# First stage of a streaming encoder step: order of the norm vectors, memory tiles, weight splits and loads

## The chip, the cores and the metric

The kernel runs on one core of a Trainium2 chip. The metric is device time of one execution in microseconds (us); lower is better. Five engines work in parallel, each through its own instructions in program order: PE (matmul; PEld is its weight load), DVE (vector), ACT (scalar), POOL (GpSimd) and SP (here it only issues transfers). They are held together by semaphores that the kernel writes out by hand: `wait_ge(s, n)` stops one engine, and everything behind it on that engine, until `s` has reached `n`.

## What is computed

One inference step (one layer) of a hybrid encoder: RMSNorm of 1152 tokens (1024 of a prompt, 8 x 16 of running streams), a wide input projection, three branches (mLSTM, a causal convolution, attention into 256 memory tokens), their merge, and a SwiGLU block. The part that the change touches is the beginning:

```python
def mem_kv(mem, g, w):
    kv = rms_norm(mem, g) @ w
    mk, mv = jnp.split(kv, 2, axis=-1)
xn = rms_norm(x, g_mix_pre)
q, k, v, o, ig, fg, glu, xq, gates = jnp.split(xn @ w_in, IN_SPLITS, axis=-1)
```

The memory has 256 rows of 1024, `w` is 1024 x 2048, and of the input projection this stage makes only the eight columns of `ig` and `fg`.

## The kernel before, in words

Every float32 product is made from three products: each operand is split into a rounded part (`hi`) and the rest (`lo`), and hi·hi, hi·lo and lo·hi are summed. For weights ACT makes `w_hi` (`split_hi`, L242 to L247) and POOL then `w_lo = w_raw - w_hi` (`split_lo`, L249 to L252). Raw weights have 4 buffers, split ones 2. A load waits for the `w_lo` of four units earlier; a `w_hi` waits for the matmuls of two units earlier (`w_used`).

The first stage (`sp_norm`, `pool_norm`, `act_norm`, `pe_norm`, `dve_norm`, L306 to L602) normalises 11 tiles of 128 rows: tiles 0 and 1 are the memory, 2 to 9 the prompt, 10 the streams. The way of tile t is:

1. SP loads it (`load_x`, L310; 3 buffers).
2. ACT sums its squares (`square`, L406).
3. DVE makes the variance (`scale`, first line, L539), POOL takes it to the power -1/2 (`rstd`, L372), DVE multiplies the tile by it (`scale`, L543, writes `x_s`).
4. PE transposes it (`turn`, L451) into PSUM.
5. DVE multiplies by the norm's gain, in two halves (`gain`, L551, writes `x_T`).
6. ACT rounds it, in two halves (`hi`, L411).
7. DVE makes the rest (`lo`, L558), which frees `x_T` for the next gain.

Beside that, 16 jobs (`kv_job(j)`, L460 to L479, 12 matmuls of 512 columns each) multiply the memory by the 16 units of its weight. The loops of ACT, POOL, PE and DVE run over j = 0 to 15 and carry one further tile in every two jobs: in the pass of an even j, DVE does `gain(t)`, `scale(t+2)`, `lo(t)` with t = j/2 + 2. On ACT that pass is `hi(t)`, `square(t+2)`, `split_hi(j+2)`, and then `split_hi(j+3)`; on POOL `rstd(t+2)`, `split_lo(j+2)`, `split_lo(j+3)`. The passes with a `square` are those of j = 0 to 12.

The seven norm vectors are loaded by ACT's queue (L398), PE transposes them in one go (L501) after the turns of tiles 0 and 1, and DVE copies them to `cols` (L572), which every `gain` reads. The convolution's history (`hist_in`, 960 KB) and taps (`tap_in`) are loaded for later use.

The stage ends with `gate_part` (L491 to L497): 72 matmuls that make the gate columns from all normalised tiles. It needs `wif_lo` (POOL, L391), both transposed halves of the memory keys (`k_T`, DVE, L568) and the last tiles. Then `end_phase` (L267) holds all engines until all are there, and the large projection begins.

Of the kernel before, what the change touches and what calls it, by code (L numbers as in the profile page):

```python
# [25 lines left out]
P = 128  # L26
# [59 lines left out]
def hybrid_step(nc, a, o):  # L86
    ctx = ExitStack()
    with ctx:
# [212 lines left out]
        def norm_dst(t):  # L301
            if t < 2:
                return mem_hi[:, :, P * t:P * (t + 1)], mem_lo[:, :, P * t:P * (t + 1)]
            return A_hi[:, :, P * (t - 2):P * (t - 1)], A_lo[:, :, P * (t - 2):P * (t - 1)]

        def sp_norm(sp):  # L306
            def load_x(t):
                if t >= 3:
                    sp.wait_ge(x_scaled, t - 2)
                sp.dma_start(x_in[:, t % 3], x_rows[t]).then_inc(x_loaded[t % 3], 16)  # L310

            def load_kv(j):
                if j >= RAW:
                    sp.wait_ge(w_lo_done, j - RAW + 1)
                sp.dma_start(two_rows(w_raw[:, j % RAW]), w_kv_v[:, 2 * (j % 4):2 * (j % 4) + 2, 512 * (j // 4):512 * (j // 4 + 1)]
                             ).then_inc(w_loaded[j % RAW], 16)
            mk, mv = (o[n][0, 0].rearrange("(z m) h d -> m z (h d)", m=P) for n in ("p_mem_k", "p_mem_v"))

            def store_kv(q):
                sp.wait_ge(kv_nat_ready, 2 * (q + 1))  # L320
                sp.dma_start((mk, mv)[q // 2][:, :, 512 * (q % 2):512 * (q % 2 + 1)], kv_nat[:, q]).then_inc(kv_stored, 16)
            load_x(0)
            load_x(1)
            load_kv(0)
            load_kv(1)
            load_x(2)
            load_kv(2)
            load_kv(3)
            sp.dma_start(hist_in, a["state_conv"][0].rearrange("(g b) r c -> (b r) g c", g=2)).then_inc(hist_loaded, 16)
            load_x(3)  # L330
            load_x(4)
            for j in range(NKV):
                if j + RAW < NKV:
                    load_kv(j + RAW)
                else:
                    u = j + RAW
                    load_w(sp, u, u % RAW, w_in_v[:, :, COLS[0][2] + (u - NKV) * P:COLS[0][2] + (u - NKV + 1) * P])
                if j % 2 == 0 and 5 + j // 2 < NX:
                    load_x(5 + j // 2)
                if j == 1:  # L340
                    sp.wait_ge(wif_zero, 1)
                    for g in range(2):
                        sp.dma_start(wif[:, :, 32 * g:32 * g + H], w_in_v[:, :, IF_COL + H * g:IF_COL + H * (g + 1)]).then_inc(wif_loaded, 16)
                if j % 4 == 3 and j > 3:
                    store_kv(j // 4 - 1)
            store_kv(3)
            sp.wait_ge(k_T_ready, 2)
            sp.dma_start(kT_d.rearrange("k p m -> p k m"), k_T[:]).then_inc(kv_stored, 16)
            sp.wait_ge(kv_stored, 16 * 5)

        def pool_norm(pool):
# [33 lines left out]
            for j in range(NKV):  # L385
                if j % 2 == 0 and j // 2 + 4 < NX:
                    rstd(j // 2 + 4)
                split_lo(pool, j + SPLIT, (j + SPLIT) % RAW)
                if j == 14:
                    pool.wait_ge(wif_hi_done, 1)  # L390
                    nc.gpsimd.tensor_tensor(wif_lo[:], wif[:], wif_hi[:].bitcast(F32), ALU.subtract).then_inc(wif_lo_done, 1)  # L391
            steps.wait()

        def act_norm(act):
            st["act"] = Steps(act, act_steps)
            for v, name in enumerate(("norm_mix_pre", "norm_ffn_pre", "mem_norm", "mlstm_head_norm",
                                      "conv_b", "conv_ln_g", "conv_ln_b")):
                act.dma_start(vec_in[v * KT:(v + 1) * KT, :], a[name][0].rearrange("(k p) -> k p", p=P)).then_inc(vec_loaded, 16)  # L398
            act.dma_start(tap_in[:], a["conv_w"][0].rearrange("w (k p) -> (w k) p", p=P)
                          .rearrange("(g r) p -> r g p", g=2)).then_inc(tap_loaded, 16)  # L400

            def square(t):
                act.wait_ge(x_loaded[t % 3], 16 * (t // 3 + 1))
                if t:
                    act.wait_ge(x_sq, t)
                nc.scalar.activation(sq[:], x_in[:, t % 3], ACT.Square, accum_out=x_ss[:, t:t + 1]).then_inc(x_sq, 1)  # L406

            def hi(t):
                for h in range(2):
                    act.wait_ge(x_gained, 2 * t + h + 1)  # L410
                    nc.scalar.copy(norm_dst(t)[0][:, 4 * h:4 * h + 4], x_T[:, t % 2, 4 * h:4 * h + 4]).then_inc(x_hi, 1)  # L411

            def keep_kv(q, z):
                if z == 0:
                    act.wait_ge(kv_half, q + 1)
                else:
                    act.wait_ge(w_used, 4 * q + 4)
                nc.scalar.copy(kv_nat[:, q, z], PS[:, kv_bank(q, z)]).then_inc(kv_nat_ready, 1)
            square(0)
            square(1)  # L420
            split_hi(act, 0, 0, 0)
            split_hi(act, 1, 0, 1)
            square(2)
            hi(0)
            hi(1)
            square(3)
            for j in range(NKV):
                if j % 2 == 0:
                    hi(j // 2 + 2)
                    if j // 2 + 4 < NX:  # L430
                        square(j // 2 + 4)
                if j % 4 == 3:
                    keep_kv(j // 4, 0)
                split_hi(act, j + SPLIT, (j + SPLIT) // RAW, (j + SPLIT) % RAW)
                if j % 4 == 3:
                    keep_kv(j // 4, 1)
                if j == 7:
                    act.wait_ge(wif_loaded, 32)
                    nc.scalar.copy(wif_hi[:], wif[:]).then_inc(wif_hi_done, 1)
            hi(LAST)  # L440

        def pe_norm(pe):
# [17 lines left out]
            def kv_job(j):  # L460
                q, s = j // 4, j % 2
                pe.wait_ge(w_lo_done, j + 1)
                hi_, lo_ = two_rows(w_hi[:, s]), two_rows(w_lo[:, s])
                for z in range(2):
                    if j == 4:
                        pe.wait_ge(hist_copied, z + 1)
                    if j == 8:
                        pe.wait_ge(hist_copied, z + 3)
                    if j == 12:
                        pe.wait_ge(kv_nat_ready, z + 3)  # L470
                    for k in range(2):
                        m = 2 * (j % 4) + k
                        tok_ = slice(P * z, P * (z + 1))
                        for n, (m_, w_) in enumerate(((mem_hi, hi_), (mem_hi, lo_), (mem_lo, hi_))):
                            last = nc.tensor.matmul(PS[:, kv_bank(q, z)], m_[:, m, tok_], w_[:, k], start=m == 0 and n == 0,
                                                    stop=m == KT - 1 and n == 2)
                    if z == 0 and j % 4 == 3:
                        last.then_inc(kv_half, 1)
                last.then_inc(w_used, 1)  # L479
# [11 lines left out]
            def gate_part(c):  # L491
                pe.wait_ge(x_lo, 3 * c + 5)
                for k in range(KT):
                    for n, (w_, m_) in enumerate(((wif_hi, A_hi), (wif_hi, A_lo), (wif_lo, A_hi))):
                        last = nc.tensor.matmul(PS[:, 5 + c, 0:TC], w_[:, k], m_[:, k, TC * c:TC * (c + 1)],  # L495
                                                start=k == 0 and n == 0, stop=k == KT - 1 and n == 2)
                return last  # L497
            turn(0)
            turn(1)
            pe.wait_ge(vec_loaded, 7 * 16)  # L500
            nc.tensor.transpose(PS[:, 7, 0:7 * KT], vec_in[:], ident[0:7 * KT, 0:7 * KT]).then_inc(vec_T, 1)  # L501
            pe.wait_ge(x_lo, 2)
            for j in range(NKV):
                if j % 2 == 0:
                    turn(j // 2 + 2)
                if j == 2:
                    pe.wait_ge(hist_loaded, 16)
# [3 lines left out]
                if j == 6:  # L511
                    pe.wait_ge(kv_nat_ready, 2)
                    hist_turn(2, 4)
                    hist_turn(3, 5)
                kv_job(j)
                if j == 12:
                    k_turn(0)
                if j == 14:
# [14 lines left out]
        def dve_norm(dve):  # L533
# [21 lines left out]
            def lo(t):  # L555
                d_hi, d_lo = norm_dst(t)
                dve.wait_ge(x_hi, 2 * t + 2)
                nc.vector.tensor_tensor(d_lo, x_T[:, t % 2], d_hi.bitcast(F32), ALU.subtract).then_inc(x_lo, 1)  # L558
# [7 lines left out]
            def k_copy(h):  # L566
                dve.wait_ge(k_turned, h + 1)
                nc.vector.tensor_copy(k_T[:, 4 * h:4 * h + 4].rearrange("p (b k) m -> p b (k m)", b=2), PS[:, 4:6]).then_inc(k_T_ready, 1)  # L568
            scale(0)
            scale(1)  # L570
            dve.wait_ge(vec_T, 1)
            nc.vector.tensor_copy(cols[:].rearrange("p v k -> p (v k)"), PS[:, 7, 0:7 * KT]).then_inc(vec_copied, 1)  # L572
            dve.wait_ge(vec_copied, 1)
            gain(0)
            gain(1)
            lo(0)
            scale(2)
            lo(1)
            scale(3)
            for j in range(0, NKV, 2):  # L580
                t = j // 2 + 2
# [1807 lines left out]
```

## Time and profile before

| what | value |
|---|---|
| median of 3 runs | 2695.86 us (2695.54 to 2695.89) |
| the profiled execution | 2698.78 us |
| its span (first to last instruction) | 2697.0 us |
| PE busy | 2627.1 us, 97% of the span |
| DVE busy | 1093.2 us, 41% |
| ACT busy | 623.6 us, 23% |
| POOL busy | 639.4 us, 24% |
| first stage (to the first matmul of the projection) | 103.37 us |

The span and every row of the trace belong to the profiled execution. Busy shares are means over stages with different limits; a single stage is read from its timeline, one engine at a time, and from what ended each idle time. A row of a timeline gives start, duration, engine, line, operation, result and operands, form, and in brackets the idle time before it with what ended it. Neighbouring instructions of one kind are merged (x2 is two of them).

### The profile page before, as it was taken

The numbers are of one execution on the slowest core, as the hardware profiler recorded it, in microseconds if no ns is written. First come the engines' busy times: TensorE is split into PE (matmuls) and PEld (weight loads), VectorE is DVE, ScalarE is ACT, GpSimd is POOL, SyncE is SP. The second block draws the span as 40 slices with busy tenths as digits, with TensorE's granted clock in tenths as the row PEclk, the third lists the DMA queues.
The fourth block names the chain that finished last, engine by engine and source line by source line (L and its number), as shares of the span: only waits on it lengthen the run. The fifth ranks groups of instructions, "written<-read, shape, count | busy, mean of one in ns | idle before, by whom it ended". The sixth has DMA issues, their size and how long they took to land.

```text
span 2697.0 us, 36560 instructions
## 1 busy us (share of the span) xinstructions
PE 2627.1 (97%) x14872; PEld 2498.7 (93%) x14872; DVE 1093.2 (41%) x1299; ACT 623.6 (23%) x904; POOL 639.4 (24%) x320
## 2 busy tenths in 40 slices
PE   6999999999999999999999998999999999999998
PEld 5899999999999999998879986988999999989897
DVE  5420399999962222216643442344121111111115
ACT  5221111111112332304431141134211111102021
POOL 6311212222221112212201131321322322314031
PEclk9999999999999999999999999999999999999999
DMA  7422333324252322354466544432201111102013
GB/s 226 125 87 84 113 131 116 119 102 147 96 179 81 100 83 93 131 162 118 125 203 212 205 175 175 154 125 79 71 27 44 47 48 40 55 24 68 18 32 141
DMA packets 270021, 294.06 MB, mean 109 GB/s; under 512 B 10954, under 2 KB 228386, under 8 KB 269888
## 3 DMA queue, kind: packets, MB, share of 16 engines
q1 hardware_dynamic: 258012, 245.00, 29.2%
q10 hardware_dynamic: 11884, 47.35, 4.4%
q8 instruction: 84, 1.38, 0.2%
q14 instruction: 41, 0.34, 0.0%
HBM read 208.27 MB, written 84.50 MB: 109 GB/s over the span
## 4 chain that ended last, share of the span: by engine, by line
PE 65%; issue 25%; POOL 5%; DVE 2%; ACT 1%; DMA 1%; PEld 0%; SPq 0%; ACTq 0%; POOLq 0%; PEldq 0%; DVEq 0%
PE PS L259 21%; PE PS L2036 20%; PE PS L2059 10%; POOL w_lo L251 4%; PE PS L2006 4%; PE PS L1268 1%; PE PS L1315 1%; PE PS L1276 1%; PE PS L1310 1%; PE PS L1616 1%; PE PS L1597 1%; PE PS L1231 1%; PE PS L1298 1%; DVE A_lo L558 0%; PEld PS L495 0%
## 5 line engine op out<-in xcount | busy, mean ns | idle before, releaser
L259 PE MATMUL PS<-A_hi,w_hi 128*128 128x384 f32 x2496 | 585.8, 336 | 9.7 <-DVE Y L1102 7.6
L259 PE MATMUL PS<-A_lo,w_hi 128*128 128x384 f32 x2496 | 582.5, 334 | 0.0
L259 PE MATMUL PS<-A_hi,w_lo 128*128 128x384 f32 x2496 | 582.4, 334 | 0.0
L251 POOL TENSOR_TENSOR w_lo<-w_raw,w_hi 128x1024 fp32r<-128x1024 f32 x120 | 316.4, 2639 | 1028.5 <-ACT w_hi L247 1028.4
L259 PEld LDWEIGHTS PS<-A_hi,w_hi 128*128 128x128 f32 x2496 | 446.6, 188 | 13.7 <-DVE Y L1102 7.9
L259 PEld LDWEIGHTS PS<-A_lo,w_hi 128*128 128x128 f32 x2496 | 446.8, 188 | 0.0
L259 PEld LDWEIGHTS PS<-A_hi,w_lo 128*128 128x128 f32 x2496 | 446.5, 188 | 0.0
L944 DVE SCALAR_TENSOR_TENSOR c_out<-ext,taps,c_out 128x1024 f32<-128x1024 f32 x480 | 424.1, 959 | 0.9 <-DVE c_out L944 0.9
L247 ACT CAST w_hi<-w_raw 128x1024 fp32r<-128x1024 f32 x120 | 126.1, 1051 | 1038.4 <-PE PS L259 1029.6
L2036 PE MATMUL PS<-A_hi,w_hi 128*128 128x384 f32 x1056 | 242.4, 334 | 0.0
L2036 PE MATMUL PS<-A_lo,w_hi 128*128 128x384 f32 x1056 | 242.4, 334 | 0.0
L2036 PE MATMUL PS<-A_hi,w_lo 128*128 128x384 f32 x1056 | 242.3, 334 | 0.0
L2036 PEld LDWEIGHTS PS<-A_hi,w_hi 128*128 128x128 f32 x1056 | 188.5, 188 | 0.4
L2036 PEld LDWEIGHTS PS<-A_lo,w_hi 128*128 128x128 f32 x1056 | 188.5, 188 | 0.0
L2036 PEld LDWEIGHTS PS<-A_hi,w_lo 128*128 128x128 f32 x1056 | 188.5, 188 | 0.0
L1949 POOL TENSOR_TENSOR fo_lo<-w_raw,fo_hi 128x1024 fp32r<-128x1024 f32 x22 | 52.7, 2396 | 407.2 <-ACT fo_hi L1944 407.2
L1949 POOL TENSOR_TENSOR w_lo<-w_raw,w_hi 128x1024 fp32r<-128x1024 f32 x44 | 105.6, 2400 | 147.3 <-ACT w_hi L1944 147.3
L2234 DVE SCALAR_TENSOR_TENSOR vb<-vb,PS 128x1152 f32<-128x1152 f32 x22 | 29.8, 1354 | 266.0 <-ACT vb L2113 266.0
L2059 PE MATMUL PS<-fo_hi,G_hi 128*128 128x512 f32 x396 | 122.7, 391 | 0.0
L2059 PE MATMUL PS<-fo_lo,G_hi 128*128 128x512 f32 x396 | 122.0, 389 | 0.0
L2059 PE MATMUL PS<-fo_hi,G_lo 128*128 128x512 f32 x396 | 122.0, 389 | 0.0
L2238 DVE SCALAR_TENSOR_TENSOR vb<-vb,PS 128x1152 f32<-128x1152 f32 x22 | 29.8, 1354 | 220.0 <-PE PS L2036 220.0
(292 smaller groups left out, 2599.4 us busy)
## 6 DMA issues: line engine op xcount, KB each, us to landing
proj_d<-stage ACTq DMA_DIRECT2D x80, 576.0 KB, 2.7
w_raw<-in_w_in SPq DMA_DIRECT2D x80, 512.0 KB, 4.1
w_raw<-in_w_ffn_in SPq DMA_DIRECT2D x44, 512.0 KB, 3.8
w_raw<-in_w_branch SPq DMA_DIRECT2D x24, 512.0 KB, 4.5
w_raw<-in_w_ffn_out SPq DMA_DIRECT2D x22, 512.0 KB, 3.5
glu<-proj_d SPq DMA_DIRECT2D x16, 576.0 KB, 5.8
gate_in<-proj_d SPq DMA_DIRECT2D x16, 576.0 KB, 6.1
part_d<-part_out SPq DMA_DIRECT2D x16, 576.0 KB, 5.2
```

The source lines that it names most:

```text
L247: nc.scalar.copy(w_hi[:, s % SPLIT, 0:kt], w_raw[:, s, 0:kt]).then_inc(w_hi_done, 1)
L251: nc.gpsimd.tensor_tensor(w_lo[:, s % SPLIT, 0:kt], w_raw[:, s, 0:kt], w_hi[:, s % SPLIT, 0:kt].bitcast(F32), ALU.subtract).then_inc(w_lo_ ...
L259: last = nc.tensor.matmul(out, w[:, k], m(k, c), start=start and k == 0 and n == 0, stop=stop and k == kt - 1 and n == 2)
L944: steps.mark(nc.vector.scalar_tensor_tensor(out=c, in0=src, scalar=tap_scalar(w, k), in1=c, op0=ALU.mult, op1=ALU.add))
L1231: last = nc.tensor.matmul(PS[:, 0, P * h:P * (h + 1)], k_in[:, b, 2 * h + z], q_in[:, b, 2 * h + z], start=z == 0, stop=z == 1)
L1268: last = nc.tensor.matmul(PS[:, 4 + h, 0:E1], q_in[:, b, 2 * h + z], C_T[:, h, z], start=z == 0, stop=z == 1)
L1949: nc.gpsimd.tensor_tensor(l_, job_raw(n), h_.bitcast(F32), ALU.subtract).then_inc(w_lo_done, 1)
L2006: last = nc.tensor.matmul(PS[:, b + z], m_, w_[:, k, 512 * z:512 * (z + 1)], start=k == 0 and n == 0, stop=k == KT - 1 and n == 2)
L2036: last = nc.tensor.matmul(PS[:, 3 * (u % 2) + c, 0:TC], w_[:, u % 2, k], m_[:, k, TC * c:TC * (c + 1)], start=k == 0 and n == 0, stop=k == ...
L2059: last = nc.tensor.matmul(PS[:, b + z], g_[:, k, P * t:P * (t + 1)], w_[:, k, 512 * z:512 * (z + 1)], start=k == 0 and n == 0, stop=k == C ...
L2234: nc.vector.scalar_tensor_tensor(out=thirds(vb[:]), in0=thirds(vb[:]), scalar=1.0, in1=PS[:, 0:3, 0:TC], op0=ALU.add, op1=ALU.mult).then_i ...
L2238: nc.vector.scalar_tensor_tensor(out=thirds(vb[:]), in0=thirds(vb[:]), scalar=0.5, in1=PS[:, 3:6, 0:TC], op0=ALU.mult, op1=ALU.mult).then_ ...
```

## The change

The same instructions are issued in another order; none is added or taken out, and no size changes. Five of the seven norm vectors and the taps move from ACT's queue to SP's. Tiles 3 and 4 are loaded ahead of the history, and tile 3 ahead of the fourth weight unit. PE transposes the norm vectors first, and waits for the memory tiles' rests one at a time inside `kv_job(0)`; `turn(2)` comes behind `kv_job(0)`. DVE copies `cols` first, and finishes tile 0 (`gain`, `lo`) before the gain of tile 1. On ACT, `hi(0)` goes ahead of `square(2)`; in the loop `square(t+2)` goes behind `split_hi(j+2)` in every pass, and for j = 0 `hi(2)` too. `wif_lo` goes from behind `split_lo(16)` to behind `split_lo(15)`.

```diff
+        def load_vec(eng, v):
+            name = ("norm_mix_pre", "norm_ffn_pre", "mem_norm", "mlstm_head_norm", "conv_b", "conv_ln_g", "conv_ln_b")[v]
+            eng.dma_start(vec_in[v * KT:(v + 1) * KT, :], a[name][0].rearrange("(k p) -> k p", p=P)).then_inc(vec_loaded, 16)
...
             load_x(0)
             load_x(1)
+            for v in (V_FFN, V_HEAD, V_CB, V_LG, V_LB):
+                load_vec(sp, v)
             load_kv(0)
             load_kv(1)
             load_x(2)
             load_kv(2)
+            load_x(3)
             load_kv(3)
+            load_x(4)
             sp.dma_start(hist_in, a["state_conv"][0].rearrange("(g b) r c -> (b r) g c", g=2)).then_inc(hist_loaded, 16)
-            load_x(3)
-            load_x(4)
+            sp.dma_start(tap_in[:], a["conv_w"][0].rearrange("w (k p) -> (w k) p", p=P)
+                         .rearrange("(g r) p -> r g p", g=2)).then_inc(tap_loaded, 16)
...
-                if j == 14:
+                if j == 13:
                     pool.wait_ge(wif_hi_done, 1)
                     nc.gpsimd.tensor_tensor(wif_lo[:], wif[:], wif_hi[:].bitcast(F32), ALU.subtract).then_inc(wif_lo_done, 1)
...
         def act_norm(act):
             st["act"] = Steps(act, act_steps)
-            for v, name in enumerate(("norm_mix_pre", "norm_ffn_pre", "mem_norm", "mlstm_head_norm",
-                                      "conv_b", "conv_ln_g", "conv_ln_b")):
-                act.dma_start(vec_in[v * KT:(v + 1) * KT, :], a[name][0].rearrange("(k p) -> k p", p=P)).then_inc(vec_loaded, 16)
-            act.dma_start(tap_in[:], a["conv_w"][0].rearrange("w (k p) -> (w k) p", p=P)
-                          .rearrange("(g r) p -> r g p", g=2)).then_inc(tap_loaded, 16)
+            load_vec(act, V_MEM)
+            load_vec(act, V_MIX)
...
             split_hi(act, 0, 0, 0)
             split_hi(act, 1, 0, 1)
+            hi(0)
             square(2)
-            hi(0)
             hi(1)
             square(3)
             for j in range(NKV):
-                if j % 2 == 0:
+                if j % 2 == 0 and j:
                     hi(j // 2 + 2)
-                    if j // 2 + 4 < NX:
-                        square(j // 2 + 4)
                 if j % 4 == 3:
                     keep_kv(j // 4, 0)
                 split_hi(act, j + SPLIT, (j + SPLIT) // RAW, (j + SPLIT) % RAW)
+                if j == 0:
+                    hi(2)
+                if j % 2 == 0 and j // 2 + 4 < NX:
+                    square(j // 2 + 4)
...
                 for z in range(2):
+                    if j == 0:
+                        pe.wait_ge(x_lo, z + 1)
...
+            pe.wait_ge(vec_loaded, 7 * 16)
+            nc.tensor.transpose(PS[:, 7, 0:7 * KT], vec_in[:], ident[0:7 * KT, 0:7 * KT]).then_inc(vec_T, 1)
             turn(0)
             turn(1)
-            pe.wait_ge(vec_loaded, 7 * 16)
-            nc.tensor.transpose(PS[:, 7, 0:7 * KT], vec_in[:], ident[0:7 * KT, 0:7 * KT]).then_inc(vec_T, 1)
-            pe.wait_ge(x_lo, 2)
             for j in range(NKV):
-                if j % 2 == 0:
+                if j % 2 == 0 and j:
                     turn(j // 2 + 2)
...
                 kv_job(j)
+                if j == 0:
+                    turn(2)
...
-            scale(0)
-            scale(1)
             dve.wait_ge(vec_T, 1)
             nc.vector.tensor_copy(cols[:].rearrange("p v k -> p (v k)"), PS[:, 7, 0:7 * KT]).then_inc(vec_copied, 1)
             dve.wait_ge(vec_copied, 1)
+            scale(0)
+            scale(1)
             gain(0)
+            lo(0)
             gain(1)
-            lo(0)
+            lo(1)
             scale(2)
-            lo(1)
             scale(3)
```

## Rows read from the trace of the kernel before

**Rows 1.** Page, part 4: the chain that ended last, by engine.

```profile
PE 65%; issue 25%; POOL 5%; DVE 2%; ACT 1%; DMA 1%; PEld 0%; SPq 0%; ACTq 0%; POOLq 0%; PEldq 0%; DVEq 0%
```

**Rows 2.** Timeline of DVE, 28 to 100 us.

```profile
32.83 1.27 DVE L551 TENSOR_TENSOR x_T<-PS,cols 128x512 f32<-128x512 f32 x2
...
40.66 1.27 DVE L551 TENSOR_TENSOR x_T<-PS,cols 128x512 f32<-128x512 f32 x2
43.67 0.15 DVE L539 TENSOR_SCALAR x_r<-x_ss 128x1 f32<-128x1 f32 x1 [1.74 <-ACT sq L406]
44.49 0.75 DVE L543 TENSOR_SCALAR x_s<-x_in,x_r 128x1024 f32<-128x1024 f32 x1 [0.67 <-POOL x_r L372]
45.16 3.41 DVE L558 TENSOR_TENSOR A_lo<-x_T,A_hi 128x1024 fp32r<-128x1024 f32 x1
...
76.47 3.40 DVE L558 TENSOR_TENSOR A_lo<-x_T,A_hi 128x1024 fp32r<-128x1024 f32 x1
```

**Rows 3.** Timeline of ACT, 28 to 100 us.

```profile
41.37 1.22 ACT L411 CAST A_hi<-x_T 128x512 fp32r<-128x512 f32 x2 [1.50 <-DVE x_T L551]
42.49 1.06 ACT L406 ACTIVATE sq<-x_in 128x1024 f32<-128x1024 f32 x1
...
54.01 1.05 ACT L247 CAST w_hi<-w_raw 128x1024 fp32r<-128x1024 f32 x1 [0.83 <-PE PS L475]
```

**Rows 4.** Timeline of POOL, 28 to 100 us.

```profile
43.90 0.56 POOL L372 TENSOR_TENSOR x_r<-x_r,minus_half 128x1 f32<-128x1 f32 x1 [0.91 <-DVE x_r L539]
44.65 6.18 POOL L251 TENSOR_TENSOR w_lo<-w_raw,w_hi 128x1024 fp32r<-128x1024 f32 x2 [0.19 <-ACT w_hi L247]
...
86.33 2.34 POOL L391 TENSOR_TENSOR wif_lo<-wif,wif_hi 128x1024 fp32r<-128x1024 f32 x1
```

**Rows 5.** Timeline of ACT, 0 to 28 us.

```profile
22.35 1.06 ACT L406 ACTIVATE sq<-x_in 128x1024 f32<-128x1024 f32 x1 [6.86 <-DMA x_in<-in_x_prompt]
```

**Rows 6.** Timeline of PE, 73 to 106 us.

```profile
81.70 1.04 PE L487 MATMUL PS<-ident,kv_nat 128*128 128x128 f32 x8
...
86.22 0.38 PE L524 MATMUL PS<-ident,tap_in 124*128 124x124 f32 x2
88.72 0.44 PE L495 MATMUL PS<-A_hi,wif_hi 128*128 128x384 f32 x1 [2.13 <-POOL wif_lo L391]
...
103.37 0.76 PE L259 MATMUL PS<-A_hi,w_hi 128*128 128x384 f32 x3 [0.26 <-PEq L269]
```

**Rows 7.** Timeline of POOL, 0 to 28 us.

```profile
8.91 0.34 POOL L376 TENSOR_SCALAR_AFFINE_SELECT later<-later 128x128 f32<-128x128 f32 x1
...
9.81 4.66 POOL L251 TENSOR_TENSOR w_lo<-w_raw,w_hi 128x1024 fp32r<-128x1024 f32 x2
16.12 0.55 POOL L372 TENSOR_TENSOR x_r<-x_r,minus_half 128x1 f32<-128x1 f32 x1 [1.64 <-DVE x_r L539]
16.61 0.95 POOL L383 MEMSET wif<- 128x1024 f32 x1
```

**Rows 8.** Timeline of DVE, 0 to 28 us.

```profile
6.60 0.15 DVE L539 TENSOR_SCALAR x_r<-x_ss 128x1 f32<-128x1 f32 x1 [5.52 <-ACT sq L406]
...
8.98 0.81 DVE L543 TENSOR_SCALAR x_s<-x_in,x_r 128x1024 f32<-128x1024 f32 x1 [0.67 <-POOL x_r L372]
12.11 0.22 DVE L572 COPY cols<-PS 128x56 f32<-128x56 f32 x1 [2.32 <-PE PS L501]
...
14.76 1.21 DVE L558 TENSOR_TENSOR mem_lo<-x_T,mem_hi 128x1024 fp32r<-128x1024 f32 x1
...
16.70 1.41 DVE L543 TENSOR_SCALAR x_s<-x_in,x_r 128x1024 f32<-128x1024 f32 x1 [0.66 <-POOL x_r L372]
...
25.03 1.28 DVE L551 TENSOR_TENSOR x_T<-PS,cols 128x512 f32<-128x512 f32 x2
```

**Rows 9.** DMA issues, 0 to 2 us: KB each, median us from issue to landing.

```profile
x_in<-in_mem_prompt SPq DMA_DIRECT2D x2, 512.0 KB, 4.2
```

**Rows 10.** PE by stretch: busy, granted clock (1.00 is full), DMA share, GB/s.

```profile
90.00:92.00 2.00, 2.00 (x9) 0.52 1.04 347
```

## The prediction

> **What bounds it now.** The page's chain of waits comes first: PE with its issue time carries nine tenths of it [rows 1], so behind the first stage any microsecond on that chain counts, and the change lies in that stage alone. What it is worth is how much sooner or later the stage ends. PE starts the projection at 103.37, at the end of 72 gate matmuls that began at 88.72 after 2.13 us of waiting for `wif_lo` [rows 6].
>
> Next come the timelines of DVE, ACT and POOL in the middle of the stage [rows 2 to 4]. One tile in two jobs, and everything repeats after 7.83 us (the gains at 32.83 and 40.66). What closes this ring? I follow it from the gain at 40.66: `hi` starts 0.71 later (41.37); `square` 1.12 after that (42.49); DVE's variance 1.18 after that (43.67); POOL's power 0.23 later (43.90), 0.55 long; DVE's `x_s` at 44.49 for 0.75; then `lo`, 45.16 to 48.57, and the next gain. So the ring is DVE, ACT, POOL, DVE in program order; PE is not in it, and POOL waits 0.91 us in it for the variance.
>
> The odd link is `lo`: 3.41 us here, 1.21 alone at 14.76 [rows 8]. POOL's two weight splits lie beside it: 6.18 us for two at 44.65 [rows 4], 4.66 for two at 9.81 [rows 7]. A split of 2.33 held back until `x_s` ends (45.24) is through at about 47.5, and 1.08 later `lo` ends. The two engines take turns: whoever holds something holds it for a whole instruction, and the other stands. `gain`, which reads PSUM, keeps its 1.27 beside a split. I use three rules from this: `x_s`, `lo` and a split exclude one another; a waiting one comes next when the other ends; `lo` ends 1.08 after its release.
>
> The opening is late for another reason: ACT stood 6.86 us for tile 3, until 22.35 [rows 5], whose load stood behind the history's.
>
> **Part 1, the opening.** The vectors now stand in front. Queued behind two tiles that land 4.2 us from issue [rows 9], I take them in at 6.3 (bounds: 5, and 11.8, just before `cols` was copied in the old order [rows 8]). With PE's transpose and the copy (0.22) `scale(0)` starts at about 6.9, before at 6.60: 0.3 later, and `x_s(1)` runs 9.3 to 10.1. The third link is the exclusion: `split_lo(0)` 10.0 to 12.3, `lo(0)` to 13.4, `split_lo(1)` to 15.7, and the gain and rounding of tile 1 fit beside it; `lo(1)` to 16.75. Then variance, power and `x_s(2)`, which again meets the memset of `wif` (1.41 us, as at 16.70 [rows 8]), ends 18.9. Tile 3 no longer stands behind the history: it is there by about 14, its square done by 16.3, so `x_s(3)` ends at 20.4 and `gain(2)` starts at 20.3. Before it was 25.03 [rows 8]: 4.7 us won. PE's `turn(2)` behind `kv_job(0)` fits, since tile 2 is scaled only at 18.9.
>
> In the pass of j = 0, ACT makes `w_hi(2)` ahead of `hi(2)`, at about 20. But on POOL `rstd(4)` still stands ahead of `split_lo(2)`, so the early `w_hi` waits there for `square(4)` (22.1), its variance (23.3) and its power (to 24.05). Then two splits and DVE's `x_s(4)` and `lo(2)` as in part 2: `gain(3)` at 30.2 instead of 32.83. **Opening: -2.6.**
>
> The five vectors and the taps moved to SP's queue cost SP issue time (0.4 us each) while its transfers are still queued anyway: nothing. ACT gives up six issues before its first square, but that square must wait for tile 0: nothing. The history lands some 2 us later and is read by PE in the pass of j = 2, near 25: nothing; if that cover went, PE would be late by the difference, at most 2. The load of tile 4 still waits for `x_s(1)`, and what stands behind it on SP's queue (history, taps, unit 4) is not needed before 25.
>
> **Part 2, the ring.** From j = 2 to 12 `split_hi(j+2)` stands between `hi(t)` and `square(t+2)`. It is 1.05 us long [rows 3], 0.95 with the overlap of neighbours that `hi` and `square` show (1.22 long, 1.12 apart). It has no other cover: it lies on the ring, since the square starts as soon as ACT is free. Its own wait, for `kv_job(j)`, is over by then. What it was meant to serve, `split_lo(j+2)`, stands behind `rstd(t+2)` on POOL and gains at most the 0.19 it waited for `w_hi` [rows 4].
>
> And that 0.19 was useful. Before, POOL's split began at 44.65, 0.16 behind `x_s` (44.49), and so lost the race. Now `w_hi` is ready more than 2 us earlier, and POOL can go on the moment its power ends, while `x_s` needs the semaphore (0.03 to 0.04 behind the power). Who wins? The trace has two such places, where a POOL instruction follows a power at once [rows 7, 8]. The select at 8.91 beats `x_s` of 8.98: it ends at 9.25, and `x_s` 0.54 behind it. The memset at 16.61 beats `x_s` of 16.70: it ends at 17.56 and `x_s` at 18.11, 0.55 behind it. POOL leads by 0.07 to 0.09 both times, and wins. So I take: the first split goes ahead of `x_s`, the second (its `w_hi` is ready too) ahead of `lo`.
>
> The new ring: 0.71 + 1.12 + 0.95 + 1.18 + 0.23 + 0.52 (power, less the overlap) + 2.33 (split) + 0.54 (`x_s` behind it) + 2.27 (second split) + 1.08 (`lo`) - 0.07 (overlap with the gain) = 10.86, against 7.83. Six of them lie between `gain(3)` and the end of `lo(8)` (79.87 before: 76.47 + 3.40 [rows 2]): 6 x 3.03. **Ring: +18.2.** The bounds: 0.95 each, 5.7 in all, if `x_s` keeps its lead; 3.3 each if ends overlap less.
>
> **Part 3, the end.** `wif_lo` follows `split_lo(15)`, done about 2.3 behind the end of `lo(8)`, while PE gets to the gate 6.7 behind it (86.6 from [rows 6], less 79.87); before, the gate began 8.85 behind it. So the wait of 2.13 goes. PE itself comes about 0.6 sooner: the transposes of the keys at 81.70 stood behind `kv_job(14)`, 1.83 behind the end of `lo(8)`, and that job's split is now done 2.3 earlier, so only DVE's copy (about 1.2, as long as any PSUM copy of 1024) stands ahead. **End: -2.7.** What is late next is PE's own work. The gate's 14.65 us stay.
>
> **Sum:** -2.6 + 18.2 - 2.7 = +12.9. It is made against the profiled execution (2698.78 us, span 2697.0, so 1.8 around it), which lies 2.9 above the median of the runs: 2711.7 there, 2708.8 for the median.
>
> **Rivals.** A: `x_s` keeps the lead. Then the ring grows by the 0.95 alone: 5.7 for six. The opening wins more, since the pass of j = 0 has no split ahead of `x_s` either: `gain(3)` at 28.1, -4.7. With -2.7 at the end: -1.7, **2694.2, no change**. It is decided at one point, who comes first behind the power; for it speaks that a lead of 0.07 is small and that both places have another POOL operation than a split. Against it, two out of two. [...] I give A 0.17.
>
> B: the ring is not set by ACT's order, because something hides `split_hi` (say the square waited for its tile's load anyway). Then -4.7 and -2.7 stand alone: -7.4, **2688.5, faster**. Against it: in the rows `square` follows `hi` with no idle time [rows 3]. 0.06.
>
> C: the vectors land late. They come on SP's queue behind two tiles, and all of DVE now waits for them. At the bound of 11.8 the opening is 5.5 later: +18.4, **2714.3**. Little speaks for it: 0.05, counted as slower. The clock also moves a little: between 90 and 92, behind its wait of 2.13, PE ran the gate with a granted clock of 0.52 [rows 10], that is at the lower of its two levels (1.2 GHz). Without that wait the gate might be about a microsecond shorter; with longer idle times in each ring it might be longer by as much.
>
> **The numbers.** About 0.2% (5.4 us) is what a measurement of this kernel can tell from no change. The forecast has 0.72, with its own range of 2704 to 2713; A 0.17, B 0.06, C 0.05. The range of 2694 to 2713 takes in the forecast and A. Slower: 0.72 and 0.05; same: 0.17; faster: 0.06.
>
> **What would show it.** Right: gains 10.9 us apart; DVE's `x_s` at some 2.9 us instead of 0.75, starting just behind POOL's split; on ACT a split between `hi` and `square` in each pass; `lo` still over 3 us; `gain(2)` near 20; the gate without a wait for `wif_lo`. Wrong: gains 8.8 apart and `x_s` at 0.75 (A), or 7.8 apart (B); `cols` copied later than 8 (C); an idle time on PE in front of a wait for the history or for `w_raw`.

## The result and the profile after

| | before | after |
|---|---|---|
| median of 5 runs each, on one chip | 2695.89 us | 2710.67 us |
| ratio, 95% interval | | 1.0054 (1.0039 to 1.0069) |
| profiled execution; span | 2698.78; 2697.0 | 2711.53; 2709.8 |
| first matmul of the projection | 103.37 | 116.92 |

The change makes the kernel slower by 14.8 us; the forecast was 12.9. Its first stage ends 13.55 later, the whole span is 12.8 longer, and the profiled execution of before lies 2.9 above its median, that of after 0.9; that is how 12.8 in the trace and 14.8 in the medians go together.

The page says little at first sight. Its parts 1 and 4 (busy times; the chain that ended last):

```profile
PE 2631.1 (97%) x14872; PEld 2501.7 (92%) x14872; DVE 1106.8 (41%) x1299; ACT 623.1 (23%) x904; POOL 634.9 (23%) x320
...
PE 64%; issue 26%; POOL 5%; DVE 3%; ACT 1%; DMA 1%; PEld 0%; SPq 0%; POOLq 0%; PEldq 0%; DVEq 0%; ACTq 0%
```

DVE is 13.6 us busier with the same 1299 instructions, and POOL 4.5 us less: a DVE instruction that is longer without doing more has stood for something. The timeline of DVE shows which (all lines of the stage are some 10 higher than before: `cols` is L580, `x_s` L553, the gain L561, `lo` L568):

```profile
7.42 0.22 DVE L580 COPY cols<-PS 128x56 f32<-128x56 f32 x1 [6.34 <-PE PS L508]
...
21.20 1.28 DVE L561 TENSOR_TENSOR x_T<-PS,cols 128x512 f32<-128x512 f32 x2
...
31.12 1.27 DVE L561 TENSOR_TENSOR x_T<-PS,cols 128x512 f32<-128x512 f32 x2
...
41.95 1.27 DVE L561 TENSOR_TENSOR x_T<-PS,cols 128x512 f32<-128x512 f32 x2
45.93 0.15 DVE L549 TENSOR_SCALAR x_r<-x_ss 128x1 f32<-128x1 f32 x1 [2.71 <-ACT sq L411]
46.76 2.85 DVE L553 TENSOR_SCALAR x_s<-x_in,x_r 128x1024 f32<-128x1024 f32 x1 [0.67 <-POOL x_r L380]
49.53 3.42 DVE L568 TENSOR_TENSOR A_lo<-x_T,A_hi 128x1024 fp32r<-128x1024 f32 x1
52.86 1.28 DVE L561 TENSOR_TENSOR x_T<-PS,cols 128x512 f32<-128x512 f32 x2
...
92.89 3.42 DVE L568 TENSOR_TENSOR A_lo<-x_T,A_hi 128x1024 fp32r<-128x1024 f32 x1
```

The gains (31.12, 41.95, 52.86) stand 10.8 to 10.9 us apart, where [rows 2] had 7.83. The variance waits 2.71 for its square instead of 1.74, and `x_s` takes 2.85 instead of 0.75. ACT and POOL in the same pass:

```profile
42.66 1.21 ACT L416 CAST A_hi<-x_T 128x512 fp32r<-128x512 f32 x2 [5.72 <-DVE x_T L561]
43.80 1.05 ACT L247 CAST w_hi<-w_raw 128x1024 fp32r<-128x1024 f32 x1
44.76 1.05 ACT L411 ACTIVATE sq<-x_in 128x1024 f32<-128x1024 f32 x1
```

```profile
46.17 0.56 POOL L380 TENSOR_TENSOR x_r<-x_r,minus_half 128x1 f32<-128x1 f32 x1 [5.22 <-DVE x_r L549]
46.69 5.17 POOL L251 TENSOR_TENSOR w_lo<-w_raw,w_hi 128x1024 fp32r<-128x1024 f32 x2
```

`w_hi` stands between rounding and square, with 0.96 from its start to the square's. On POOL the split follows the power without a gap, at 46.69; `x_s` starts 0.07 behind it and ends at 49.61, once the first split is through. In [rows 4] the split started 0.19 behind the power's end, and 0.16 behind `x_s`.

The end of the stage, on PE, and its granted clock in the stretch before (busy, clock, DMA share, GB/s):

```profile
101.11 0.63 PE L484 MATMUL PS<-w_lo,mem_hi 128*128 128x512 f32 x1
...
102.60 0.39 PE L484 MATMUL PS<-w_hi,mem_lo 128*128 128x512 f32 x1
...
103.84 0.42 PE L504 MATMUL PS<-A_hi,wif_hi 128*128 128x384 f32 x1
...
116.92 0.77 PE L259 MATMUL PS<-A_hi,w_hi 128*128 128x384 f32 x3 [0.26 <-PEq L269]
```

```profile
98.00:102.00 4.00, 4.00 (x16) 0.62 0.59 203
```

The gate no longer waits for `wif_lo`: it begins at 103.84 straight behind PE's own work. That work, `kv_job(15)`, ran largely at the lower clock (0.62 granted from 98 to 102; matmuls of 0.63 us instead of 0.39). The gate itself then ran at full clock and took 13.08 us, where before it took 14.65 with the drop of [rows 10].

### The profile page after: what moved, and what is told of

Same layout as the page of the kernel before. It is cut to its first block, busy times and chain, and to the rows that moved or that the text cites. A ratio compares the mean times of both kernels' runs of the same rounds, so it can differ in the third digit from the quotient of the medians.

```text
span 2709.8 us, 36561 instructions
## 1 busy us (share of the span) xinstructions
PE 2631.1 (97%) x14872; PEld 2501.7 (92%) x14872; DVE 1106.8 (41%) x1299; ACT 623.1 (23%) x904; POOL 634.9 (23%) x320
## 4 chain that ended last, share of the span: by engine, by line
PE 64%; issue 26%; POOL 5%; DVE 3%; ACT 1%; DMA 1%; PEld 0%; SPq 0%; POOLq 0%; PEldq 0%; DVEq 0%; ACTq 0%
PE PS L259 21%; PE PS L2046 20%; PE PS L2069 10%; POOL w_lo L251 4%; PE PS L2016 4%; PE PS L1278 1%; PE PS L1325 1%; PE PS L1286 1%; PE PS L1320 1%; PE PS L1626 1%; DVE A_lo L568 1%; PE PS L1607 1%; PE PS L1241 1%; PE PS L1308 1%; DMA Y<-part_d 0%
```

## The experiments

Each ratio is to the kernel before, run on the same chip; its median there was 2697.22 for experiments 1, 2, 3 and 6, 2697.07 for 4, 7, 8 and the first run of 9, 2696.45 for 5 and the second run of 9. The quoted expectations count the runs in the order in which they were made: their first run is experiment 1 here, the second run experiment 3, the spacer run experiment 4, the seventh run experiment 9.

**1. The ring put back.** In the changed kernel, the square again ahead of the split from j = 2 on:

```diff
                 if j % 2 == 0 and j:
                     hi(j // 2 + 2)
+                    if j // 2 + 4 < NX:
+                        square(j // 2 + 4)
...
                 if j == 0:
                     hi(2)
-                if j % 2 == 0 and j // 2 + 4 < NX:
-                    square(j // 2 + 4)
+                    square(4)
```

> The changed kernel with one thing put back: from j = 2 on, square(t+2) stands ahead of split_hi(j+2) again; the opening's new order, the loads and the earlier wif_lo stay. Theory (the loss is the ring alone, 10.86 against 7.83 us, six times 3.03): gains 7.8 us apart, x_s at 0.75 us, gain(3) still near 31.1, the end of lo(8) near 78.2 instead of 96.3, the projection from about 98 (before: 103.4); in all 18 us below the changed kernel, that is 2691 to 2693, and 3 to 5 below the kernel before. Rival (the loss comes from the new order of loads and vectors, which the ring only passes on): gains stay above 10 us apart and the time stays within 3 us of 2711.

Measured: 2692.49 us, ratio 0.9985 (0.9976 to 0.9994). DVE's gains and PE's first matmul of the projection:

```profile
31.22 1.27 DVE L562 TENSOR_TENSOR x_T<-PS,cols 128x512 f32<-128x512 f32 x2
...
39.02 1.27 DVE L562 TENSOR_TENSOR x_T<-PS,cols 128x512 f32<-128x512 f32 x2
```

```profile
98.03 0.76 PE L259 MATMUL PS<-A_hi,w_hi 128*128 128x384 f32 x3 [0.26 <-PEq L269]
```

The opening is as in the changed kernel (31.22 against 31.12), these two gains are 7.80 apart, and the stage ends 18.9 us sooner than the changed kernel's. The six passes are not alike (6.98 to 8.96 us; in two of them `lo` takes 1.22 and the next gain waits for PE), but their mean is 7.80 too, from 31.22 to the end of `lo(8)` at 78.01. That one place on ACT carries the loss, and the rest of the change is worth some 4.7 us. The rival falls.

**2. The ring alone.** In the kernel before, that move and no other:

```diff
                 if j % 2 == 0:
                     hi(j // 2 + 2)
-                    if j // 2 + 4 < NX:
-                        square(j // 2 + 4)
+                if j == 0:
+                    square(4)
...
                 split_hi(act, j + SPLIT, (j + SPLIT) // RAW, (j + SPLIT) % RAW)
+                if j % 2 == 0 and j and j // 2 + 4 < NX:
+                    square(j // 2 + 4)
```

> The kernel before with that one move alone: from j = 2 on, square(t+2) stands behind split_hi(j+2); everything else as before. Theory: gain(3) at 32.8 as before, then gains 10.86 us apart, six rings of 3.03 more; the end is the old one, with the gate still waiting for wif_lo. 18 us above the kernel before: 2712 to 2716. Rival A's price (0.95 each): gains 8.8 apart, 2700 to 2703. If the loss needed the new opening: no change, 2696.

Measured: 2715.48 us, ratio 1.0068 (1.0053 to 1.0084), 18.3 us above the kernel before. DVE:

```profile
44.73 1.27 DVE L553 TENSOR_TENSOR x_T<-PS,cols 128x512 f32<-128x512 f32 x2
...
49.51 2.82 DVE L545 TENSOR_SCALAR x_s<-x_in,x_r 128x1024 f32<-128x1024 f32 x1 [0.67 <-POOL x_r L372]
...
55.57 1.28 DVE L553 TENSOR_TENSOR x_T<-PS,cols 128x512 f32<-128x512 f32 x2
```

Gains 10.84 apart (the first pair 11.24) and `x_s` at 2.82 in the old surroundings too. Put in or taken out, the move is worth 18 to 19 us.

**3. Two terms? A wait on POOL.** The 3.03 a pass was made of 0.95 (the split on the ring) and 2.1 (POOL ahead of `x_s`). To take the second away, POOL was made to wait for the scaled tile:

```diff
                     rstd(j // 2 + 4)
+                    pool.wait_ge(x_scaled, j // 2 + 5)
                 split_lo(pool, j + SPLIT, (j + SPLIT) % RAW)
```

> The changed kernel with one wait added: POOL waits, behind each rstd(t+2) of the loop, for the scaled tile t+2 before split_lo(j+2). ACT's order stays as changed. Theory (two terms: 0.95 for split_hi on the ring, and 2.1 because POOL's split gets ahead of x_s): x_s back to 0.75 us, gains 8.8 to 8.9 us apart instead of 10.86, so 7 x 2.0 = 14 us below the changed kernel, 2695 to 2699; about the time of rival A of the prediction. Rival (the whole 3.03 is ACT's later square, and x_s being long is only time in which it would have waited anyway): gains stay at 10.8 and the time at 2710 to 2712, or above for the added wait.

Measured: 2715.43 us, ratio 1.0065 (1.0049 to 1.0080): a miss, for neither theory. DVE, POOL and ACT of one pass:

```profile
49.59 0.75 DVE L554 TENSOR_SCALAR x_s<-x_in,x_r 128x1024 f32<-128x1024 f32 x1 [0.67 <-POOL x_r L380]
50.25 1.22 DVE L569 TENSOR_TENSOR A_lo<-x_T,A_hi 128x1024 fp32r<-128x1024 f32 x1
51.39 1.28 DVE L562 TENSOR_TENSOR x_T<-PS,cols 128x512 f32<-128x512 f32 x2
```

```profile
50.42 5.62 POOL L251 TENSOR_TENSOR w_lo<-w_raw,w_hi 128x1024 fp32r<-128x1024 f32 x2 [0.87 <-DVE x_s L554]
```

```profile
46.63 1.05 ACT L247 CAST w_hi<-w_raw 128x1024 fp32r<-128x1024 f32 x1 [5.11 <-PE PS L485]
```

`x_s` is back to 0.75 as foreseen, but the wait gave `lo` the lead as well (50.25, ahead of the split of 50.42, and 1.22 us long). So the next gain came 0.97 us behind the start of the splits, where the changed kernel has 6.17 (52.86 less 46.69), and `split_hi(j+2)`, now early in ACT's pass, stood 5.11 us for `kv_job(j)`, with the square behind it. What DVE won was given back through PE: the gains stand 10.2 to 12.7 apart. The run doesn't separate the two terms; it shows that the ring has a second way round, through PE's matmuls, once the split stands ahead of the square.

**4. A spacer instead of a wait.** Three small memsets on POOL between power and split, into a tile that nothing reads, in the changed kernel:

```diff
                     rstd(j // 2 + 4)
+                    for i in range(3):
+                        nc.gpsimd.memset(spare[:, 12 * (j // 2) + 4 * i:12 * (j // 2) + 4 * i + 4], 0.0)
                 split_lo(pool, j + SPLIT, (j + SPLIT) % RAW)
```

> The changed kernel with three memsets of four columns on POOL (0.1 us each at most) between each rstd(t+2) of the loop and split_lo(j+2), into a tile that nothing reads. Unlike the wait of the second run they only set POOL's start back by 0.2 to 0.3 us, so x_s should come first and the split still ahead of lo, as before the change. Theory: x_s back to 0.75 us, lo still at 3.4, gains 8.8 us apart (up to 9.5 where PE's clock falls and the split of the rounded weights waits for PE): 2695 to 2700. So 2 us in each ring hang on who comes first by 0.1 us. Rival (the ring is set by the place of split_hi whoever comes first, and PE would take over as in the second run): gains at 10.5 or more, 2709 or more.

Measured: 2711.2 us, ratio 1.0055 (1.0039 to 1.0070). POOL and DVE:

```profile
24.87 0.17 POOL L398 MEMSET spare<- 128x4 f32 x3
24.99 5.12 POOL L252 TENSOR_TENSOR w_lo<-w_raw,w_hi 128x1024 fp32r<-128x1024 f32 x2
```

```profile
24.96 2.92 DVE L556 TENSOR_SCALAR x_s<-x_in,x_r 128x1024 f32<-128x1024 f32 x1 [0.66 <-POOL x_r L381]
```

The memsets cost 0.12 in all, less than I had put. The split now starts 0.03 behind `x_s`, and still goes first, in all seven passes (`x_s` 2.92 to 2.94). The time agrees with the rival's number, but the run did not make the state that it was to test.

**5. A longer spacer.** Eight memsets (`range(8)`, 32 columns a pass):

> As the spacer run, with eight small memsets instead of three, so that POOL's split starts about 0.2 us behind x_s (in the spacer run it was 0.03 behind and still went first; in the kernel before 0.16 behind, and x_s went first). Theory: x_s back to 0.75 us, the split ahead of lo (3.4 us); rings in which split_hi(j+2) finds kv_job(j) done are 8.8 us long, that is 0.95 + 0.1 above the 7.83 of before and 2 below the 10.9 of the changed kernel. Rings in which PE runs at its lower clock are longer, since kv_job(j) then ends up to 2.3 us behind the moment at which split_hi(j+2) wants it: 2697 to 2706 in all. Rival (split_hi's place alone makes 10.9, whoever is first): gains at 10.5 or more everywhere, with split_hi waiting for PE in every ring, 2709 or more.

Measured: 2704.57 us, ratio 1.0031 (1.0019 to 1.0043). Two passes, on POOL, DVE and ACT, and PE's stretches (busy, granted clock, DMA share, GB/s):

```profile
46.69 6.13 POOL L252 TENSOR_TENSOR w_lo<-w_raw,w_hi 128x1024 fp32r<-128x1024 f32 x2
```

```profile
46.50 0.78 DVE L556 TENSOR_SCALAR x_s<-x_in,x_r 128x1024 f32<-128x1024 f32 x1 [0.68 <-POOL x_r L381]
47.20 3.36 DVE L571 TENSOR_TENSOR A_lo<-x_T,A_hi 128x1024 fp32r<-128x1024 f32 x1
50.48 1.27 DVE L564 TENSOR_TENSOR x_T<-PS,cols 128x512 f32<-128x512 f32 x2
...
59.59 1.27 DVE L564 TENSOR_TENSOR x_T<-PS,cols 128x512 f32<-128x512 f32 x2
```

```profile
43.54 1.05 ACT L248 CAST w_hi<-w_raw 128x1024 fp32r<-128x1024 f32 x1 [1.83 <-PE PS L487]
...
52.65 1.05 ACT L248 CAST w_hi<-w_raw 128x1024 fp32r<-128x1024 f32 x1 [0.23 <-PE PS L487]
```

```profile
40.00:50.00 10.00, 8.36 (x39) 0.85 0.48 156
50.00:60.00 10.00, 7.81 (x38) 1.00 0.65 212
```

Now the split starts 0.19 behind `x_s`, and the old order is there: `x_s` 0.78, then the split, then `lo`. The pass from 50.48 is 9.11 us long, of which 0.23 was ACT's wait for PE: 8.88 without it, as the theory had it (0.95 + 0.1 above 7.83). So who comes first behind the power is worth 2 us a pass where nothing else takes over: 10.86 less 8.88. But in most passes something does. The one before is 10.70 long (the gains at 39.78 and 50.48), with 1.83 of waiting for `kv_job(j)`, in a stretch where PE's clock was granted at 0.85. In all, POOL's lead cost the changed kernel some 6 to 7 us (2704.57 against 2711.2 of the short spacer; in the traces the projection starts at 110.82 against 117.65), not the 14 of seven full passes. What remains above experiment 1 is 12.1 in the medians and 12.8 in the traces (110.82 against 98.03). It goes with the split's place on ACT and the memsets: six times 0.95 + 0.1, and six waits for `kv_job(j)` of 0.23 to 1.83, 8.5 in sum, less the 2.0 by which `gain(3)` now comes sooner.

**6. The end alone.** In the kernel before, `wif_lo` behind `split_lo(15)` (the condition `j == 14` on POOL becomes `j == 13`):

> The kernel before with wif_lo alone moved to behind split_lo(15). Theory: the gate no longer waits for wif_lo; it starts when PE gets there, 2.1 us sooner (86.6 instead of 88.7), and with its clock drop gone up to 1.6 shorter: 2692.2 to 2693.8. Rival: wif_lo, now ahead of lo(9), holds DVE's lo(9) and the second half of the keys' transposes back, and the gate starts at the old time: 2695.5 to 2696.5.

Measured: 2694.42 us, ratio 0.9991 (0.9982 to 1.0000), 2.8 us below, which the interval hardly tells from no change; a little above the expected range, as the kernel before was 1.3 above its earlier median. PE:

```profile
86.02 0.42 PE L495 MATMUL PS<-A_hi,wif_hi 128*128 128x384 f32 x1 [0.20 <-issue]
...
99.09 0.77 PE L259 MATMUL PS<-A_hi,w_hi 128*128 128x384 f32 x3 [0.26 <-PEq L269]
```

The gate starts 2.7 us sooner than in [rows 6] and takes 13.07 instead of 14.65, without a clock drop: 4.3 in the stage. Of the 2.7, 0.8 is there already at the end of `lo(8)` (79.08, before 79.87), ahead of anything that `wif_lo` touches. The gate does not wait for `wif_lo` any more; the rival falls.

**7. The vectors on ACT's queue.** In the changed kernel, `load_vec(act, v)` for all seven, the memory's and the mix's first; a single execution.

> The changed kernel with all seven norm vectors issued on ACT's queue, the memory's and the mix's first; nothing else is put back. Theory (the vectors are late, at 6.9 us, because they stand behind two tiles on SP's queue): they land earlier, cols is copied at 6.3 or before instead of 7.4, and gain(3) comes 0.5 to 1 sooner than 31.1. Rival (the vectors take that long on any queue, as the transfers share the same engines, or ACT's issues push tile 0's square back as far): cols at 7 or later, gain(3) at 31 or later.

Measured: 2711.26 us. A miss: `cols` is copied later, not sooner, and `gain(3)` comes at 32.60; both lie where the rival put them.

```profile
8.93 0.21 DVE L580 COPY cols<-PS 128x56 f32<-128x56 f32 x1 [7.84 <-PE PS L508]
```

8.93 against 7.42, though ACT had issued the last vector by 3.75. So the vectors do not land sooner for leaving SP's queue. But SP then also issues its first two weight units (512 KB each) from 1.74 on, amid the vectors, instead of from 3.51 on, behind them, and the run does not separate the two. What makes the vectors late stays open.

**8. The loads and the end alone.** In the kernel before, the two lines of loads and `wif_lo`:

```diff
             load_kv(2)
+            load_x(3)
             load_kv(3)
+            load_x(4)
             sp.dma_start(hist_in, ...
-            load_x(3)
-            load_x(4)
```

> The kernel before with two parts of the change alone: tiles 3 and 4 loaded ahead of the history (tile 3 ahead of weight unit 3 too), and wif_lo behind split_lo(15). Vectors, tile order, ACT's order as before. Theory (the opening's gain is the load of tile 3 and nothing else): square(3) before 16 instead of 22.4, gain(2) at 20.2 to 21.5 instead of 25.0, gain(3) at 28 to 29; with the end's 2.7 to 4.3, 2687 to 2690, that is 7 to 9 below the kernel before. Rival (the new order of tiles and vectors is needed too): gain(3) within 1 us of 31.1 or later, 2691 to 2693.

Measured: 2689.31 us, ratio 0.9972 (0.9961 to 0.9983), 7.8 us below the kernel before. DVE:

```profile
20.70 1.35 DVE L551 TENSOR_TENSOR x_T<-PS,cols 128x512 f32<-128x512 f32 x2
...
29.20 1.29 DVE L551 TENSOR_TENSOR x_T<-PS,cols 128x512 f32<-128x512 f32 x2 [2.71 <-PE PS L451]
```

`gain(2)` at 20.70 (changed kernel: 21.20, before: 25.03) and `gain(3)` at 29.20 (changed: 31.12): the opening's gain is the loads of tiles 3 and 4 ahead of the history (the wait in [rows 5] was for tile 3). The new order of vectors, tiles and j = 0 adds nothing to it here. In the changed kernel it even loses 2 us before `gain(3)`, where POOL's split goes ahead of `x_s(4)` for the first time; with that taken away, experiment 5 has `gain(3)` at 29.18.

**9. A version below both.** Experiment 1 showed program order to be the ring. `lo` belongs to it by program order alone: `x_T` has two buffers, so it is the gain after the next, and not the next one, that needs the `x_T` that a `lo` frees. So DVE's `lo(t)` was also moved, in the kernel of experiment 1:

```diff
+                lo(t)
                 if t + 2 < NX:
                     scale(t + 2)
-                lo(t)
```

> The first run's kernel (square ahead of split_hi) with one more move: DVE makes lo(t) ahead of scale(t+2) in every pass. Theory (the ring is program order alone): lo leaves the ring of square, power and scaling; POOL's own work is next, the power 0.55, two splits of 2.3 and the two DVE instructions that exclude it, about 7.0 to 7.2 a pass instead of 7.8: 4 to 5 us below the first run, 2686 to 2689. Rival: lo now runs into the second split of the pass before and loses there what it gains, gains 7.8 apart and 2691 to 2693.

Measured: 2685.46 us, ratio 0.9958 (0.9944 to 0.9972): 11.6 us below the kernel before on that chip. DVE:

```profile
27.88 1.27 DVE L562 TENSOR_TENSOR x_T<-PS,cols 128x512 f32<-128x512 f32 x2
...
30.21 1.21 DVE L569 TENSOR_TENSOR A_lo<-x_T,A_hi 128x1024 fp32r<-128x1024 f32 x1
...
32.15 2.87 DVE L554 TENSOR_SCALAR x_s<-x_in,x_r 128x1024 f32<-128x1024 f32 x1 [0.67 <-POOL x_r L380]
34.93 1.27 DVE L562 TENSOR_TENSOR x_T<-PS,cols 128x512 f32<-128x512 f32 x2
...
54.90 1.29 DVE L562 TENSOR_TENSOR x_T<-PS,cols 128x512 f32<-128x512 f32 x2 [1.03 <-PE PS L459]
```

The pass shown takes 7.05 us, with `lo` alone at 1.21. The length is the expected one, the reason is not POOL's own work: POOL still stands 1.33 us before the power of 31.56. POOL's split leads here too (`x_s` 2.87), in the first four passes; from the gain at 54.90 on, each gain waits 1.0 to 2.0 us for PE's transposes. The same move on experiment 8's kernel:

> The kernel before with three moves: tiles 3 and 4 loaded ahead of the history, wif_lo behind split_lo(15), and DVE's lo(t) ahead of scale(t+2); the rest of the change left out. Theory: gain(3) at 26.5 to 28, passes of 7.0 to 7.4, 2682 to 2686, at or a little below the seventh run's 2685.5, as the opening without the vectors first is up to 1.5 us shorter. Rival: without the new order of the opening the first two passes lose it again, 2686 to 2689.

Measured: 2688.22 us, ratio 0.9968 (0.9956 to 0.9980). It fell in the rival's range: little below experiment 8, and above experiment 9. DVE, and PE in one stretch (busy, granted clock, DMA share, GB/s):

```profile
35.08 1.29 DVE L551 TENSOR_TENSOR x_T<-PS,cols 128x512 f32<-128x512 f32 x2 [1.53 <-PE PS L451]
```

```profile
30.00:40.00 10.00, 9.57 (x46) 1.00 0.70 231
```

`gain(3)` (27.91) and the passes (7.0 to 8.1) came as expected, but every gain from there on waits 1.2 to 2.3 us for PE, which is busy for 9.6 of 10 us at full clock. So PE looks like the next limit behind the ring; no run here tests that.

## Why the prediction was right

Forecast 2708.8, measured 2710.67, inside the range and inside the forecast's own (2704 to 2713). The 1.9 between them is mostly the base: the profiled execution lay 2.9 above its median before and 0.9 after. Its terms, each from the two profiles:

| step | forecast | measured |
|---|---|---|
| opening, to `gain(3)` | -2.6 | -1.7 (32.83 to 31.12) |
| ring, `gain(3)` to the end of `lo(8)` | +18.2 | +18.15 (65.19, was 47.04) |
| end, from there to the gate | -2.7 | -1.3 (7.53, was 8.85) |
| the gate | 0 | -1.6 (13.08, was 14.65) |
| sum | +12.9 | +13.55 |

The ring was forecast; the rest came close by luck in part, as the misses of opening, end and gate (+0.9, +1.4, -1.6) nearly cancel.

**The ring** held in its length, and in each piece: 10.86 forecast, 10.8 to 10.9 measured, from `w_hi`'s 0.95 to the `x_s` of 2.85. The step that decided, that POOL's split comes ahead of `x_s`, was drawn from two places in the trace of before, and is what the trace after has in all seven passes. The Trainium skill (GPSIMD Engine Reference, § 3.1 Elementwise) gives a GpSimd instruction two software dispatch hops, where DVE's has one. No row here times these hops; the rows show that they did not put POOL behind: its split is recorded 0.04 before the power's end (46.69, with the power from 46.17 for 0.56), and even started 0.03 later than `x_s` it went first (experiment 4).

**Rival A's price was wrong**, though that decided nothing. It put the ring at 0.95 more if `x_s` kept the lead, and the time at 2694.2. Experiment 5 made that case, with 0.1 a pass for its memsets: 2704.57. The step that failed is "Its own wait, for `kv_job(j)`, is over by then". That was true with POOL ahead, where the ring is long; in the shorter ring, with PE's clock granted at about 0.85, `split_hi` waited up to 1.83 us a pass for it (1.46 to 1.83 in the five passes in stretches granted 0.83 to 0.85, 0.23 in the one at full clock).

**The opening** was 0.9 too good. The vectors came at 7.1, not at 6.3, `scale(0)` began at 7.67 (7.42 + 0.25 for `cols`), not at 6.9, and every step behind is later by the same 0.8 to 0.9 (`gain(2)` 21.20, forecast 20.3). The mis-sized term is the landing of the vectors; it counts because `cols` now stands ahead of `scale(0)`, whose sum of squares was ready at 5.74.

**The end** was forecast 1.4 too short, and the gate 1.6 too long. Both are PE's clock: `kv_job(15)` ran mostly at the lower level (4.42 us from 98.41 to 102.83; before 2.85), and the gate, which had run there in part before [rows 10], did not. The wait of 2.13 for `wif_lo` went, as experiment 6 shows by itself.

Rival B (no ring) is refuted by experiments 1 and 2, rival C (vectors at 11.8) by `cols` at 7.42.

## What to carry to other kernels

In a software pipeline over several in-order engines, write the ring down first: the pass costs what stands on it in program order, so an instruction moved in front of a ring member costs at least its full length in every pass, however idle its engine looks (ACT was 23% busy over the span, and about half in this stage), and helps only if its consumer isn't itself queued behind the ring (here `split_lo` behind `rstd`). Ask also what a wait kept apart: `split_lo`'s 0.19 us for `w_hi` looked like a loss and was what let DVE's scaling go first. And split a change into its parts before judging it: here two of them (the loads, `wif_lo`) were worth 7.8 us, and one move on ACT cost 18.

## What the runs showed of the hardware that I had not expected

Between POOL's split and DVE's `x_s`, the recorded starts don't tell the winner by their sign: POOL went first with its start 0.03 us behind (experiment 4) and DVE with a lead of 0.19 (experiment 5) or 0.16 (before). The turn seems to lie between; in experiments 4 and 5 the memsets still run as `x_s` starts, so these two do not show the contest between `x_s` and the split alone.

Seven 4 KB loads, issued on ACT's queue by 3.75 us, let `cols` be made only at 8.93; with five of them on SP's queue behind two tiles of 512 KB, at 7.42. In the first case SP's first two weight units were issued by 2.70, in the second from 3.51 on; which of the two differences counts was not separated.

PE's clock was granted below full in stretches of this stage of the changed kernel (0.87 from 30 to 40, 0.78 from 40 to 50), whose passes left PE standing for up to 4.2 us at a time. That made `kv_job(15)` 1.6 us longer, where before the gate was slow by as much. Such a stretch comes and goes with the other engines' order: in experiment 6 both ran at full clock (1.00 from 80 to 99).
